# In each attention step: scores, then the weighted sum, then the next head's products or a turn

**Profiler page.** One profiled execution on the slowest core, in us unless ns is written; L12 is line 12 of the kernel. 1 busy time (PEld: TensorE's weight loads), 2 busy tenths in 40 slices (PEclk: granted clock), 3 DMA queues, 4 the chain that ended last, 5 costly groups with the idle time before them and its releaser, 6 DMA issues.

```text
span 2489.8 us, 52248 instructions; the slowest of 8 cores (2481.8 to 2489.8 us)
## 1 busy us (share of the span) xinstructions
PE 2082.9 (84%) x16731; PEld 1204.5 (48%) x16914; DVE 1391.9 (56%) x3610; ACT 1613.6 (65%) x2116; POOL 152.0 (6%) x282
## 2 busy tenths in 40 slices
PE   2688899577888789788878978887898888899999
PEld 1333333244455456445645644564564456555444
DVE  2678788876545654654565465456555654632211
ACT  2777777545776777677677767776776777893000
POOL 1110000001000100100010010001000000100000
PEclk8899999888999999999999999999999999899999
DMA  6552111002000200200020020002000000702665
GB/s 142 185 55 41 30 33 33 30 5 22 6 6 4 27 6 6 23 8 6 4 27 6 4 24 8 6 4 26 6 4 6 10 6 4 140 30 88 223 238 183
DMA packets 102931, 106.57 MB, mean 43 GB/s; under 512 B 53731, under 2 KB 87948, under 8 KB 102668
## 3 DMA queue, kind: packets, MB, share of 16 engines
q1 hardware_dynamic: 45772, 69.13, 9.0%
q0 software_dynamic: 52288, 17.30, 6.8%
q10 hardware_dynamic: 4608, 16.78, 1.7%
HBM read 86.93 MB, written 33.57 MB: 48 GB/s over the span
## 4 chain that ended last, share of the span: by engine, by line
PE 55%; DVE 17%; issue 15%; ACT 9%; DMA 2%; DVEq 1%; ACTq 0%; POOL 0%; SPq 0%; another core or an unknown queue 0%; POOLq 0%
PE ps L549 12%; PE ps L484 10%; PE ps L518 9%; PE ps L571 9%; PE ps L466 9%; ACT pt L696 4%; DVE ps L977 4%; PE ps L411 3%; ACT rq L660 2%; DVE gf L867 2%; DVE uu L796 1%; PE ps L432 1%; DVE zf L837 1%; DVE uu L788 1%; DVE accs L887 1%
## 5 line engine op out<-in xcount | busy, mean ns | idle before, releaser
L696 ACT ACTIVATE pt<-ps 128x1024 bf16<-128x1024 f32 (+3 forms) x1152 | 1082.0, 956 | 428.5 <-PE ps L519 238.9
L549 PE MATMUL ps<-Vh,pt 128*128 128x129 bf16 x8448 | 689.4, 222 | 25.7 <-DVE yat L893 7.0
L549 PEld LDWEIGHTS ps<-Vh,pt 128*128 128x128 bf16 x8448 | 551.8, 99 | 183.9 <-issue 93.0
L518 PE MATMUL ps<-qT,kT 64*128 64x512 bf16 (+3 forms) x1152 | 427.5, 371 | 88.4 <-ACT pt L696 85.3
L519 PE MATMUL ps<-qT,kT 64*128 64x512 bf16 (+3 forms) x1152 | 431.2, 374 | 0.0
L466 PE MATMUL ps<-xT,wqk 128*128 128x512 bf16 x942 | 279.4, 399 | 72.4 <-ACT rq L660 59.8
L484 PE MATMUL ps<-wvg,xT 128*128 128x256 bf16 x2048 | 282.6, 275 | 35.4 <-DVE gf L867 29.0
L977 DVE TENSOR_TENSOR ps<-ps,biasT 128x256 f32<-128x256 f32 (+1 forms) x624 | 203.9, 374 | 171.4 <-PE ps L519 169.6
L484 PEld LDWEIGHTS ps<-wvg,xT 128*128 128x128 bf16 x2048 | 174.9, 98 | 132.6 <-issue 114.4
L571 PE MATMUL ps<-wo,mixc 128*128 128x512 bf16 x1003 | 220.1, 379 | 1.4 <-issue 0.3
L518 PEld LDWEIGHTS ps<-qT,kT 64*128 64x128 bf16 x1152 | 106.8, 93 | 221.2 <-issue 121.2
(11 more groups left out here) (100 smaller groups left out, 2152.0 us busy)
## 6 DMA issues: line engine op xcount, KB each, us to landing
xa<-x SPq DMA_DIRECT2D x16, 1024.0 KB, 5.5
mixc<-mixscr SPq DMA_DIRECT2D x8, 2048.0 KB, 12.8
xres<-x SPq DMA_DIRECT2D x32, 512.0 KB, 7.2
out<-ores ACTq DMA_DIRECT2D x32, 512.0 KB, 5.9
mixscr<-ylb SPq DMA_DIRECT2D x64, 128.0 KB, 1.9
mixscr<-yat SPq DMA_DIRECT2D x64, 128.0 KB, 1.9
wl<-w_in POOLq DMA_DIRECT2D x16, 256.0 KB, 6.8
wqk<-w_in POOLq DMA_DIRECT2D x16, 256.0 KB, 8.0
```

Source lines behind the costliest of these rows:

```text
L518: e.matmul(ps[:, b, c0:512], kT[h % 2][0:64, kb * 128:(kb + 1) * 128], qT[h % 2][0:64, qc * 512 + c0:(qc + 1) * 512], start=True, stop=True)
L549: r = e.matmul(ps[:, 4 + a // 3, o0:o0 + 129], pt[f % NPT][:, comp, j * 128:(j + 1) * 128], Vh[h % 2][:, kb, 0:129], start=(kb == 0 and a ...
L696: e.activation(out=pt[g % NPT][:, :, c0:512], in_=ps[:, b:b + 2, c0:512], func=AF.Exp).then_inc(sem["a_exp"], 1)
```

**Starting point.**

- median of 3 executions: 2494.47 us (2493.16 to 2672.71)
- profiled execution: 2491.34 us, span 2489.8 us
- busy over the span: TensorE, ScalarE, VectorE: 84%, 65%, 56%
- 640 to 2140 us of the span (attention only): L549 weighted sum: 588.3 us in 7232 products
- the same stretch: exponential of full width (L696): 839.9 us in 823
- whole span: additions of the bias (L977): 624, two in a step
- granted TensorE clock over the span: 0.96 of full speed

**Reference program.**

```python
q = rms_norm(zq, q_norm_gain[l])
k = rms_norm(zk, k_norm_gain[l])
...
s1 = jnp.einsum("bhqd,bhkd->bhqk", q1i, k1).astype(jnp.float32) * scale + bias
s2 = jnp.einsum("bhqd,bhkd->bhqk", q2i, k2).astype(jnp.float32) * scale + bias
p1 = jax.nn.softmax(jnp.where(mask, s1, NEG_INF), axis=-1)
p2 = jax.nn.softmax(jnp.where(mask, s2, NEG_INF), axis=-1)
p = (p1 - lam * p2).astype(vt.dtype)
return jnp.einsum("bhqk,bhkv->bhqv", p, vt)
...
att = rms_norm(att, subln_gain[l]) * (1.0 - lam_init)
y_att = att.reshape(bsz, s, ATT_WIDTH) * jax.nn.silu(g_att)
```

**Patch.** TensorE's part of a step is reordered. Before: scores of g, job of g, weighted sum of g-2. After: scores of g, weighted sum of g-2, job of g. The lists of VectorE and ScalarE stay as they are.

```diff
                     e.matmul(ps[:, b + 1, c0:512], kT[h % 2][64:128, kb * 128:(kb + 1) * 128],
                              qT[h % 2][64:128, qc * 512 + c0:(qc + 1) * 512], start=True, stop=True).then_inc(sem["p_s"], 1)
-                    if g in Y_STEP:
-                        turn_y(Y_STEP[g])
-                    elif h < 7 and i in SLOT:
-                        job = SLOT[i]
-                        if job[0] == "qk":
-                            unit_qk(h + 1, job[1], job[2], job[3])
-                        elif job[0] == "ss":
-                            unit_ss(h + 1, job[1])
-                        else:
-                            unit_vg(h + 1, job[1], job[2], job[3])
                 if g >= 2:
                     f = g - 2
...
                     r.then_inc(sem["p_pv"], 1)
+                if g < NG:
+                    h, i = divmod(g, NST)
+                    if g in Y_STEP:
+                        turn_y(Y_STEP[g])
+                    elif h < 7 and i in SLOT:
+                        job = SLOT[i]
+                        if job[0] == "qk":
+                            unit_qk(h + 1, job[1], job[2], job[3])
+                        elif job[0] == "ss":
+                            unit_ss(h + 1, job[1])
+                        else:
+                            unit_vg(h + 1, job[1], job[2], job[3])
```

**Effect.** New time over old: 0.9935, so faster.

The change makes the kernel a little faster: 2476.61 us median (2474.85 to 2477.82) against 2493.81 us, ratio 0.9935, 95% interval 0.9916 to 0.9955. Single executions far above the rest, like the 2672.71 us of before, are left out of the ratios.

A forecast was written before the change was run, and what follows sets the result against it. The prediction took the kernel as bound, where the change acts, by TensorE and the handovers that stop it, bank 7 among them. It set 34 us won against 6 us charged and forecast 2464 us, range 2436 to 2494.

The forecast's parts named there:

- main cause: Bank 7: the product after a sum of squares waits for a logarithm behind an exponential; reordering saves 0.30 us.
- term of 34 us: Chain from zf's eviction to the next product: 2.63 us becomes 2.33, saving 0.30 in each of 7 x 16 units.
- charge for the bias: Scores following a unit's last product: bias addition waits for the eviction, some 0.45 us late; 6 us charged.
- most of the delay would hide: About 60 bias steps following a unit's end: most delay hides, since a score buffer has two steps of slack.
- outcome of 2521 us: Slower case, chance 0.06: the 60 bias delays show in full, 27 us, and the freed wait moves to the next exponential.
- The wait of the scores for the exponential stays: TensorE's scores waiting for ScalarE: unchanged, since between two scores the same work lies before and after.

**Why the prediction was right, and where it was off.**

The forecast was 2464 us, a gain of 30; the gain measured is 17 (2493.81 to 2476.61), in the direction forecast and inside the range of 2436 to 2494. The terms of the forecast, 34 us won and 6 lost, make 28; it comes to 2464 when they are taken off the profiled execution of 2491.34 us, and to 2466 from the median of 2494.47.

Added up over the attention steps, as the mean of the cores, the change won 24.8 us at the sums of squares and lost 4.9 at the first change of chunk in the heads (step 6), 2.2 at one step with a bias (step 140) and 1.9 in the last head; the rest cancels to 0.1, and 15.6 are left. What the last head lost was not followed up.

**The main cause was named rightly, and it is shown.** The prediction said that the first projection product after a sum of squares, which needs the same PSUM bank, waits because ScalarE empties the bank by a logarithm only behind an exponential whose scores were issued just before, and that a weighted sum put between scores and sum of squares would shorten that by 0.30 us. In the 42 places clear of bias additions and turns, the step of the sum of squares and the next one together went from 3.396 to 3.098 us, 0.298 less. With TensorE's order of before and only ScalarE's list turned round, logarithm first, the same two steps took 3.051 us and the kernel 2463.28 us (0.9885 of before): it is the place of the logarithm that the product pays for. Neither half of the move does it alone: with only the sums of squares put behind the weighted sum the kernel took 0.9999 of before, with only the other jobs (projection products, gates, turns) put there 1.0028. So a weighted sum between scores and sum of squares, which is how the prediction put it, is not enough. The timelines show what else it takes: the sum of squares has to come when the eviction of the projection and most of the exponential are over, and the next product has to have a second weighted sum ahead of it, which covers the logarithm. The prediction counted its chain from the eviction and so got the size of both together, but it did not name the second weighted sum. The gain of turning ScalarE's list and that of the change were not tried together.

The order of ScalarE's own list shows in the timeline of before: the logarithm started at 1508.49, when the exponential (1507.57 to 1508.59) was nearly through, though its sum of squares had ended at 1508.03. The Trainium skill, in "TensorE: Matmul & The Clock Gate", section "Architectural detail: the array is 16× 32×32, not 1× 128×128", says that ScalarE and VectorE take their instructions strictly first in, first out; the trace agrees.

**The term of 34 us was mis-sized.** The term was 0.30 us in each of 7 x 16 projection units. Its last handover (0.36) was read off a product whose first record is missing, about 0.2 us late, but in the old chain and the new one alike, so their difference held. The count did not. Measured over all units, the steps from the sum of squares to the next job won 24.8 us. The 42 places named above brought 12.5 us, 0.30 each; the other 70 brought about 12.2, 0.17 each. Seven of these bring nothing, because there the sum of squares itself comes late and the logarithm waits for it and not for the exponential. One of the seven, which follows a turn, in the fourth head of the kernel after (timeline):

```profile
1276.52 0.38 PE L475 MATMUL ps<-zsq,bones 128*128 128x512 bf16 x1 [0.68 <-DVE yat L895]
...
1277.05 0.60 ACT L662 ACTIVATE rq<-ps 128x512 f32<-128x512 f32 x1 [0.59 <-PE ps L475]
```

It waits 0.68 us for the turn's eviction, and ScalarE stands idle for 0.59 until it is done; the pair of steps is as long as before to 0.01 us. One unit read from a timeline was taken for all.

**A term was missing.** The prediction had no line for the places where the accumulators change hands: the first weighted sum of a chunk of queries waits until VectorE has copied the sums of the chunk before. At the first such place, step 6 of the heads, the change lost 4.9 us (0.36 to 0.85 us in each of the first seven heads). In the fifth head TensorE waited 0.95 us there. The copy began 2.13 us after the old chunk's last weighted sum, where it had been 0.73, since VectorE empties a projection unit ahead of it and the change lets that unit end later; and the weighted sum now stands in front of the job that used to fill the time. With the job left ahead of the first weighted sum of each chunk (64 steps) and the change everywhere else, the kernel took 2458.80 us (0.9865 of before) and the attention steps 18.7 us less than with the change, 34.3 less than before. At step 6 and the two steps after it this kernel took 5.5 us less than the change, which had lost 4.9 there; at the other starts of chunks, where the change lost nothing in sum, it took 13.1 less. So the prediction missed 4.9 us of loss, and the change has half of the gain that this other order has.

**The charge for the bias was named, at another size and place.** The prediction put 6 us for bias additions held up behind the eviction of a unit that ends right before, in some 60 steps. By the kernel's tables 58 bias steps directly follow such an end, 42 that of a projection unit and 16 that of a turn. In 28 of the 42 nothing changed; the other 14 hold a turn themselves and win 6.0 us, and the 16 behind a turn lose 6.0, so that nothing is lost there in sum. The one such loss that stands out in the step lengths is step 140, 0.317 us in each of 7 heads, 2.2 us. It is not right behind a unit: the last gate unit of a head ends two steps before the scores whose addition is late, and the addition starts only behind VectorE's write of the gate (Gh), as the timeline of the fourth head with the change shows:

```profile
1437.97 0.42 DVE L881 TENSOR_TENSOR Gh<-g,sgb_s 128x256 bf16<-128x256 f32 x1
1438.31 1.32 DVE L979 TENSOR_TENSOR ps<-ps,biasT 128x128 f32<-128x128 f32 x4
```

The addition begins 0.83 us after its scores (1437.48), where it was 0.51 in the same head and core before. The prediction said that most of the delay would hide, and that held; the outcome of 2521 us, with all delays in full, did not come near. That the charge of 6 us is near to what was lost in all away from the sums of squares (9.1 us) is luck: it was lost elsewhere, for another reason.

**"The wait of the scores for the exponential stays"** held only roughly: between 640 and 2140 us it rose from 69.4 to 80.4 us on core 6 and from 68.7 to 93.3 on core 4.

**What to carry to other kernels.**

When a job is handed from one engine to a second and back, count what work of the first lies between, and what stands ahead of the job in the second's list: the same work in another order can cover the round trip, and turning the second engine's list can do as much. Check the new order at the seams too, where buffers change hands: an order that is best in the plain steps can put a waiting instruction ahead of the work that used to fill its wait, and can make the copy that it waits for later. A wait that falls in the totals is a gain only where the steps get shorter with it: here 20.2 us of waits for gates fell away and bought nothing. A gain read at one place is worth its size times the places that look like it, not times all places of that name.

**What the runs showed of the hardware that was not expected.**

In heads 2 to 7 TensorE's clock falls to half once in the kernel before, near step 12, and it stays there for some steps. Busy time by stretch in the fourth head, before (PE, PEld, DVE, ACT, POOL with counts, granted clock, DMA share, GB/s):

```profile
1249.00:1253.00 4.00, 1.33 (x9) 0.57 (x9) 2.60 (x14) 2.89 (x4) 2.31 (x4) 0.82 1.01 86
1253.00:1255.00 2.00, 1.57 (x5) 0.58 (x5) 0.00 (x0) 1.72 (x3) 0.78 (x2) 0.50 1.12 98
1255.00:1257.00 2.00, 2.00 (x8) 0.73 (x8) 1.74 (x4) 1.41 (x2) 0.00 (x0) 0.50 1.56 152
1257.00:1259.00 2.00, 1.84 (x16) 1.13 (x15) 0.81 (x4) 0.42 (x1) 0.00 (x0) 0.65 1.10 111
1259.00:1261.00 2.00, 1.76 (x24) 1.12 (x21) 1.68 (x4) 1.63 (x2) 0.00 (x0) 1.00 0.03 3
```

TensorE was busy for 1.33 of 4 us while ScalarE loaded a table ahead of the logarithm (1.28 us) and the next product waited 2.43; then the granted clock was 0.50, 1.2 GHz, for about 7 us (as the shares in the five lines add up), and three products took 1.44 us where they take 0.81 at full clock. The steps here (14 to 16 of a head) are 0.31 us longer with the change, as a mean of heads 2 to 7. The granted clock of the traces goes with that. As the mean of the cores, the clock was at half for 8.3 us near step 12 of these heads before and for 9.5 with the change. In heads 2, 4 and 6, where it lasted 2.6 to 3.4 us longer, the three steps took 0.58, 0.85 and 0.74 us more; in head 5, where it lasted 2.6 us less, they took 0.67 less; in heads 3 and 7 (0.4 us longer, and the same) they took 0.32 and 0.04 more. That the clock causes it is not shown by a run, and what would bring it back sooner was not tried.
